# Squares taken from the banks ahead of VectorE's copies, and one weight remainder moved ahead of them

### What is the reference?

```python
x = x + hier_moe(rms_norm(x, norm2_g), router_group, router_expert, w_gate, w_up, w_down)   # end of block one
...
xf = x.astype(float32)                                                                   # start of block two
u = (xf * rsqrt(mean(xf * xf, axis=-1) + 1e-6)) * m_norm
zxbcdt = u @ m_in                                                                        # 1024 x 5152
```

### Which lines change?

ScalarE takes the squares of this norm from the PSUM banks and no longer from x. VectorE's copies of the banks to x now wait for the squares of their bank. VectorE's remainder of the first unit of m_in (`lo(0)`) stands ahead of the copies; it stood behind them.

```diff
@@ ScalarE
             hi(0)
-            squares(2)
+            for half in range(2):
+                act.wait_ge(scatter_ps, npass * (2 * QUADS) + half)
+                for t in range(TT):
+                    act.activation(hn[:, t, 512 * half:512 * half + 512], banks[2 * t + half][:, :], ACT.Square,
+                                   accum_out=ss[:, 2, half, t:t + 1]).then_inc(ss_ready, 1)
             act.wait_ge(used_e, last_pass + last_user(HI_SLOTS[1]))
             hi(1)
@@ VectorE
             dve.tensor_tensor(wdt_lo, wdt[:, :, :], wdt_hi.bitcast(F32), ALU.subtract).then_inc(dt_dve, 1)
+            lo(0)
             for half in range(2):
-                dve.wait_ge(scatter_ps, npass * (2 * QUADS) + half)
                 for t in range(TT):
+                    dve.wait_ge(ss_ready, 8 + 2 * half + t + 1)
                     dve.tensor_copy(x[:, t, 512 * half:512 * half + 512], banks[2 * t + half][:, :])\
                        .then_inc(x_ready, 1)
             dve.wait_ge(x_ready, 8)
@@
-            lo(0)
             norm(2)
             turn(3, G("m_norm"), split=True)
             lo(1, 2, 3)
```

### What does the profiler show before the change?

How to read it: one execution, slowest core, us unless ns; L and a number is a source line. 1 busy time by engine, 2 the same in 40 slices (tenths; PEclk the granted TensorE clock), 3 DMA queues, 4 the chain that set the end, 5 groups by cost and what they waited for, 6 DMA issues and landing times.

```text
span 842.7 us, 11770 instructions
## 1 busy us (share of the span) xinstructions
PE 754.6 (90%) x4746; PEld 577.8 (69%) x4746; DVE 423.5 (50%) x735; ACT 342.7 (41%) x522; POOL 100.8 (12%) x118
## 2 busy tenths in 40 slices
PE   5999889899986877869999999799998999898997
PEld 4787678556542442449998888477886887676885
DVE  5655754611111101177877556465669645555463
ACT  6644653100000000154666456525357445746251
POOL 0223100000000000010000574520000404000000
PEclk9999899999998998979999999979999999898699
DMA  9977439699999999962555122206554556111101
GB/s 342 378 258 274 177 126 423 257 423 420 404 420 421 420 420 420 389 224 102 200 200 199 56 98 99 100 0 216 184 199 147 167 185 200 50 51 51 37 14 51
DMA packets 59942, 185.48 MB, mean 220 GB/s; under 512 B 4720, under 2 KB 5616, under 8 KB 48496
## 3 DMA queue, kind: packets, MB, share of 16 engines
q1 hardware_dynamic: 59744, 184.67, 58.1%
q10 hardware_dynamic: 144, 0.05, 0.0%
HBM read 183.66 MB, written 1.05 MB: 219 GB/s over the span
## 4 chain that ended last, share of the span: by engine, by line
PE 66%; DMA 11%; DVE 10%; ACT 6%; POOL 3%; issue 2%; SPq 2%; DVEq 0%; ACTq 0%; POOLq 0%
PE bank L1643 10%; PE bank L1645 10%; PE bank L1644 10%; PE bank L1825 4%; DMA x_residual<-in_w_down 3%; DMA arena<-in_w_down 3%; DMA ring<-in_w_gate 3%; PE bank L1920 3%; PE bank L1921 3%; PE bank L1922 3%; PE bank L1799 3%; PE bank L1867 3%; DVE ring_r L1099 2%; PE bank L1836 2%; PE bank L2089 2%
## 5 line engine op out<-in xcount | busy, mean ns | idle before, releaser
L1099 DVE TENSOR_TENSOR ring_r<-ring,ring_r 128x2048 fp32r<-128x2048 f32 x71 | 162.8, 2311 | 50.0 <-ACT ring_r L648 49.9
L1643 PE MATMUL bank<-ring_r 128*128 128x512 f32 x352 | 141.3, 401 | 14.8 <-DVE ring_r L1147 10.0
L648 ACT ACTIVATE ring_r<-ring 128x2048 fp32r<-128x2048 f32 x71 | 134.8, 1914 | 36.7 <-PE bank L1645 33.7
L1644 PE MATMUL bank<-ring_r 128*128 128x512 f32 x352 | 138.8, 394 | 0.0
L1645 PE MATMUL bank<-ring_r,hT_r 128*128 128x512 f32 x352 | 138.7, 394 | 0.0
L1643 PEld LDWEIGHTS bank<-ring_r 128*128 128x128 f32 x352 | 67.2, 191 | 29.3 <-DVE ring_r L1147 10.0
L1645 PEld LDWEIGHTS bank<-ring_r,hT_r 128*128 128x128 f32 x352 | 67.1, 191 | 14.5
L1644 PEld LDWEIGHTS bank<-ring_r 128*128 128x128 f32 x352 | 67.3, 191 | 13.3
L1825 PE MATMUL bank<-ring,arena 128*32 128x256 f32 x640 | 64.2, 392 | 8.9 <-DMA ring<-in_w_gate 8.9
L1371 DVE TENSOR_TENSOR wr<-bank,wr 128x256 f32<-128x256 f32 x8 | 3.4, 424 | 128.3 <-ACT wr L785 128.3
L1825 PE MATMUL bank<-arena 128*32 128x256 f32 x384 | 52.4, 420 | 6.4 <-DMA arena<-in_w_gate 6.4
(11 more groups left out here) (284 smaller groups left out, 1346.4 us busy)
## 6 DMA issues: line engine op xcount, KB each, us to landing
ring<-in_w_up SPq DMA_DIRECT2D x28, 1024.0 KB, 24.0
arena<-in_w_gate SPq DMA_DIRECT2D x20, 1024.0 KB, 21.5
ring<-in_m_in SPq DMA_DIRECT2D x20, 1024.0 KB, 7.5
arena<-in_w_down SPq DMA_DIRECT2D x16, 1024.0 KB, 23.0
ring<-in_w_gate SPq DMA_DIRECT2D x12, 1024.0 KB, 15.1
ring<-in_w_in SPq DMA_DIRECT2D x11, 1024.0 KB, 12.2
ring<-in_m_out SPq DMA_DIRECT2D x8, 1024.0 KB, 5.1
ring<-in_ple_gate SPq DMA_DIRECT2D x8, 1024.0 KB, 5.3
```

The lines of the kernel that those rows point to most:

```text
L648: act.activation(w_hi(h, of), ring[:, of.slot(of.split[h]), :], ACT.Copy).then_inc(w_hi_ready, 1)
L1099: dve.tensor_tensor(ring_r[:, slot, :], ring[:, slot, :], w_hi(h, of).bitcast(F32), ALU.subtract)\
L1643: pe.matmul(banks[bank0 + t][:, :], a, wh[:, k, :], start=kt == 0, stop=False)
L1644: pe.matmul(banks[bank0 + t][:, :], a, wl[:, k, :], start=False, stop=False)
```

### What were the times without the change?

| | |
|---|---|
| median of 3 runs | 847.04 us (843.42 to 851.22) |
| the profiled execution | 844.54 us, span 842.7 us, mean granted clock 0.952 |
| TensorE matmul busy | 754.6 us (90%) |
| VectorE busy | 423.5 us (50%) |
| ScalarE busy | 342.7 us (41%) |
| GpSimd busy | 100.8 us (12%) |
| chain that ended last | TensorE 66%, DMA 11%, VectorE 10%, ScalarE 6%, GpSimd 3% |
| the stretch of the change | about 357 to 372 us of the span |

### Faster or slower?

Run time stayed within half a per cent, down by 0.4%.

| | kernel before | changed kernel |
|---|---|---|
| median | 843.60 us (14 runs, 842.09 to 851.22) | 840.39 us (14 runs, 837.07 to 843.57) |
| ratio, 95% interval | | 0.996 (0.9941 to 0.9979) |
| the profiled execution | 844.54 us, span 842.7 us | 838.60 us, span 836.8 us |
| mean granted clock of it | 0.952 | 0.958 |

The change makes the kernel faster by 0.4%, 3.2 us. The first three runs of the kernel before had a median of 847.04 us; with 14 runs it is 843.60. The mean granted clock is the share of its full speed that TensorE was granted, averaged over one execution.

What follows compares the result with a forecast made beforehand. TensorE was taken to wait for a serial chain at the norm and to be busy without a gap behind it. From the 847.04 us start, 0.7 us saved, with nothing for the remainder's move, gave a stated 846.0 us, range 842.0 to 850.0.

Steps and rivals of the forecast that it cites:

- a saving of 0.7 us: At the norm where TensorE waits: taking VectorE's copies out of the serial chain gains 0.73 us, about 0.1% of the time.
- The squares come sooner by 0.73 us.: ScalarE's squares from the banks: last one starts near 360.33 instead of 361.06, with GpSimd and the scaling as much earlier.
- The remainder was hidden behind GpSimd before, so moving it gives nothing itself.: VectorE's 2.29 us remainder of the first unit: it already ran behind GpSimd's work, so moving it gains nothing itself.
- VectorE has 0.85 us of slack.: VectorE's new order, remainder then four 0.65 us copies, ends about 362.85, 0.85 us ahead of the scaling near 363.7.
- Lead and end.: Behind the seam TensorE is busy without a gap, so the 0.7 us gained there was expected to reach the end.
- The rival, the first unit's load 2 us later.: Load lands 2 us later, remainder holds copies past the root: scaling about 1 us later, 848 us; no separate chance given.

### Why was the prediction wrong?

Forecast were 846.0 us, 842.0 to 850.0, from a saving of 0.7 us; measured were 840.39 us and 3.2 us less than before. Times "after the mark" count from the start of VectorE's last copy of an expert's result, which the change can't have moved. The remainder is VectorE's subtraction of two SBUF tensors (128x2048) for the first unit of m_in. The lead is how much sooner after the mark the scaling into hn starts than in the kernel before.

- **The squares come sooner by 0.73 us.** Right: the last square started 0.77 us sooner after the mark, and a square from a bank took 0.59 us, forecast 0.60.
- **"The remainder was hidden behind GpSimd before, so moving it gives nothing itself."** This is the step that failed. The remainder was not hidden behind GpSimd, GpSimd stood still behind it. GpSimd's addition of 128x2 numbers took 1.46 us in the kernel before and ended within 0.05 us of VectorE's subtraction of two SBUF tensors; with the subtraction out of the way it took 0.19 to 0.20 us. With the remainder alone moved behind the transposes, and nothing else changed, the scaling started 1.19 us sooner, though the time stayed at 843.16 us (ratio 0.9994), as the remainder then stood in front of TensorE's products. The sign was in the trace of before: GpSimd's next step, a pass over the same 128x2 numbers, took 0.19 us there. The Trainium skill has the rule, in "SBUF — State Buffer", section "Who interferes with whom": a VectorE instruction with two SBUF inputs contends with a GpSimd instruction that reads SBUF, and the one that comes second waits for all of the first. The trace agrees, 363.37 against 363.32 us.
- **VectorE has 0.85 us of slack.** Right by the forecast root, gone by the real one. The copies ended 5.64 us after the mark (5.9 forecast), but the root was ready at 5.42 us (6.8 forecast), so the copies now end last by 0.2 us, and the lead was 1.85 us: 0.77 from the squares and 1.26 from GpSimd's addition, less 0.18 for that wait.
- **Lead and end.** Forecast was that the seam's lead reaches the end, as TensorE is busy without a gap behind it. It was not quite: it waited once more, 2.8 us for the split of the transposed activations, but did so in both kernels, and from 380 to 530 us it was busy for 145.80 of 150 us in both. To compare runs at the same clock, a straight line of time against mean granted clock was laid through 99 runs of the kernel before: 0.60 us for 0.001. At the same mean clock the lead does reach the end: 1.85 us of lead, 2.14 us (standard error 0.13) of time.
- **The clock.** The forecast had no term for it. The changed kernel's 38 runs had a mean clock of 0.9555 against 0.9528, which at 0.60 us for 0.001 is 1.7 us more; with the 2.1 us it makes up the 3.8 us by which the means of all these runs differ (843.66 and 839.86). Whether that part hangs on the lead is argued and not shown. With 0.46 us of the lead taken back by an idle VectorE operation the mean clock was 0.9531 and the time 841.94 us, with 0.79 us 0.9512 and 843.90 us, no faster than before; but with 2.36 us taken back the clock was 0.9540, and samples of the kernel before lay from 0.9520 to 0.9543. Which stretch of low clock goes away, and by what, stays open: two executions of the kernel before had granted clocks of 0.74 and 0.87 in one place (760 to 800 us), a difference larger than the one to be explained.
- **The starting level.** The forecast set out from 847.04 us, the median of three runs from 843.42 to 851.22; over 14 runs it was 843.60. That is 3.4 us of the 5.6 by which 846.0 missed; with the range moved down by as much, 840.39 would lie in it, though the forecast saving, 0.7 us, would still stand against 3.2. The forecast's own sum doesn't give 846.0 either: 847.04 less 0.7 is 846.3.
- **The rival, the first unit's load 2 us later.** Its working doesn't come out: with 2 us more ScalarE's high part ends at 359.29, the remainder at 361.58 and the four copies at 364.16, which is 0.3 us sooner than the scaling of before (364.46) and not 1 us later. The load wasn't late: the high part started 1.48 us ahead of the mark, 1.56 in the kernel before.

The main cause of the measured outcome is the scaling of the norm starting 1.85 us sooner while TensorE waits for it, which is worth 2.1 us at the same clock; the rest of the difference, 1.7 us, came with TensorE's higher mean clock, whose cause stays open. The 1.85 us take both halves of the change: the squares from the banks alone bring 0.50 us there, as the remainder then stands on VectorE when the root is ready; the remainder moved ahead alone costs 0.40 us, as it then stands in front of copies and squares. Together the root comes early, since squares need no copies and GpSimd isn't held, and VectorE has done its work by then.

### What carries over to other kernels?

Work "hidden" on one engine while another has the critical step is only hidden if the two don't hold each other up: look at the duration of the critical instruction itself, and compare it with its like elsewhere (1.46 us against 0.19 or 0.20), before calling an overlap free. Of two edits that were made together, either alone may bring little or harm, so a test of one part doesn't price it. Where single executions differ in the clock by more than the change is worth, compare runs at the same mean granted clock, and take more than three of them.

### What did the runs show of the hardware that was not expected?

- The lock between VectorE and GpSimd showed in one direction. With the squares taken from the banks but the remainder left behind the copies, GpSimd's last step ran from 361.17 to 361.86 and VectorE's subtraction of two SBUF tensors started beside it at 361.25, and took 2.29 us, as with nothing beside it (2.28 in the changed kernel); VectorE's next instruction started at 363.46. The Trainium skill, in "SBUF — State Buffer", section "SBUF: two separate sides", says that the second of the two is blocked for the whole of the first instruction; that was not seen here, though a GpSimd span in the profile is rough.
- A delay of 0.79 us by one idle operation on VectorE, in one place of the changed 840 us kernel, moved the ratio to the kernel before from 0.994 to 0.996 up to 1.0003, which is 3.6 to 5.3 us; at the same mean clock it moved the time by 1.3 us (-2.14 to -0.81), and the rest came with the clock of TensorE. The mean clock of a sample of 12 runs of one kernel is itself uncertain by up to 0.001, or 0.6 us. In the changed kernel the mean clock of an execution lay anywhere from 0.950 to 0.962, worth 7 us.
